# The last h2 rows are scaled by ScalarE and stored ahead of the third expert's weights; later weights follow the first gather; rank products in one pass

## The chip, the cores and the metric

The kernel runs on one core of a Trainium2 chip. The metric is the device time of one execution in microseconds (us); 495.05 us is the median of three timed runs of the kernel before (494.01 to 495.76). The engines are TensorE (PE, with its weight loads as PEld), VectorE (DVE), ScalarE (ACT), GpSimd (POOL) and SyncE (SP, which here only issues DMAs). Each engine works through its own instructions in order and waits for the others by semaphores.

## The reference, cut to what matters

One layer of a streaming encoder is applied to 512 prompt tokens and 64 tokens of a running stream, 576 rows of 1024 numbers. Attention and a recurrence come first, and their outputs go through W_o and are added to x. Then each token picks one group of four experts and two experts in it, and the two experts' outputs are added, weighted:

```python
x = x + jnp.concatenate([att, rec], axis=-1) @ w_o
x = x + hier_moe(rmsnorm(x, norm2_g), w_rg, b_rg, w_re, b_re, w_gate, w_up, w_down)

g_idx = jnp.argmax(g_logits, axis=-1)
e_logits = jnp.einsum('blg,blge->ble', jax.nn.one_hot(g_idx, N_GROUPS, dtype=f32), e_all)
e_top, e_idx = lax.top_k(e_logits, TOP_K)
for e in range(N_EXPERTS):
    y = (jax.nn.silu(h @ w_gate[e]) * (h @ w_up[e])) @ w_down[e]
    out = out + gates[..., e:e + 1] * y.astype(f32)
```

There are 16 experts; w_gate and w_up are 1024 x 256 each and w_down is 256 x 1024, all fp32: 2 MiB of gate and up and 1 MiB of down for one expert.

## The kernel before, in words

The 576 tokens are held as five tiles (NT = 5): t = 0 to 3 have 128 rows, t = 4 has 64. The kernel computes an expert only for the tokens that chose it. For that it writes the normed rows (h2) to a table in HBM (h2_dram, h_rows in the profile), makes a list of token numbers for each expert, and gathers rows by that list into SBUF (xg) with indirect DMAs of POOL. Every expert has 96 slots in the list, so that four experts fill three blocks of 128 rows; a turn is three blocks (PER = 3, UNROLL = 4), and there are four turns.

The stretch that the change touches lies between the last products with W_o and the first products of the experts. Its steps, with the names in the code:

- Each tile has its sum of squares taken by ACT (second_norm), its statistic made by POOL (rstd(1, t)), and its normed rows by DVE (make_h2). For the last tile DVE does this in two steps. scale_h2 multiplies by the gain only, and signals h2_ready; scale_rows multiplies by the statistic later, and signals h2_ready again. In between PE turns the unscaled rows (turn_h2), ACT copies them to h2T (h2T_half, two copies for the last two tiles), and PE multiplies them with the router's weights (route); take_logits then applies the statistic to the logits.
- DVE's pick(t) makes from the logits which two experts a row has. PE's rank_before and rank_own count, with products of ones, how many rows ahead of a row chose the same expert; this is the row's slot. DVE's mark_slots(t) makes a one-hot row of it, and PE's slots_of(t) sums, over all tiles, the token numbers into their slots. DVE's fill writes the lists as integers (table_tok), one column for each block, and signals table_ready for each column.
- PE's rank products are fp32 products; in the profile each such product is two instructions (x2). mark_slots of the last tile waits until the totals over all tiles (two more products behind rank_own(4)) are done too.
- SP stores the rows with store_h2(t), and loads experts' weights into four slots (expert(slot, e, first, last): parts 0 and 1 are gate and up, part 2 is down). Its order around the change: gate and up of expert 0; the store of t = 3; a state; gate and up of expert 1; gate and up of expert 2, once W_o's products are done (out_ready); the store of t = 4; gate and up of expert 3; and, once the first gather has landed (gathered[0]), the four down parts. In the later turns a slot's weights are loaded when PE is done with the slot's last ones (gu_ready, y_ready).
- POOL clears xg once W_o's products are done, loads the final gain (gf) and waits for the stores of all five tiles and for table_ready. Then it starts the first three gathers. In the kernel before, ACT's squares of the last tile are written into xg as scrap, so the clear stands behind them.
- PE does 30 products that nobody reads (decay_m by itself, 256 columns) before it waits for the first gather; then it turns the gathered rows (turn_half), multiplies them with gate and up (L2085), and so on, block after block.

## Time and profile before

| what | value |
|---|---|
| timed runs, median (lowest to highest) | 495.05 us (494.01 to 495.76) |
| profiled execution, first to last instruction (its span; it has no timing of its own beside it) | 489.9 us |
| median of the timed runs less that span | 5.15 us |
| granted PE clock, mean over the span | 0.958 |
| PE busy, DVE, ACT, POOL | 90%, 51%, 32%, 19% of the span |
| chain that ended last | PE 78%, DVE 10%, DMA 6%, ACT 3% |
| HBM read and written | 85.75 MB and 11.80 MB |

The page says how busy each engine was and which chain of work ended last. A group of instructions is named by line, engine, operation and tiles (written <- read); the line numbers are those of the kernel before. The timeline gives start, duration, engine, line, operation, operands, and in brackets how long the engine had been idle and who let it go. A row of a DMA engine's issue (SPq, or POOL's DMA) shows the time of issuing; when the data has landed is another view.

### The profile page before, as it was taken

How to read it: one execution, taken by the hardware profiler on the slowest of the kernel's cores; microseconds unless marked ns; L12 is line 12 of the kernel's file. 1: busy time of each engine (PE TensorE's matmuls, PEld its weight loads, DVE VectorE, ACT ScalarE, POOL GpSimd, SP SyncE). 2: the span in 40 equal slices, each digit the busy share in tenths (PEclk: the TensorE clock that was granted, in tenths of full speed). 3: DMA queues.
4: the chain of work that ended last, by engine and by line, in shares of the span. 5: the costliest groups of instructions: out<-in, count | busy, mean ns of one | idle time of the engine just before them, and what ended most of it. 6: DMA issues, size and time to landing. Idle time of an engine off the chain costs nothing.

```text
span 489.9 us, 7956 instructions
## 1 busy us (share of the span) xinstructions
PE 440.4 (90%) x3093; PEld 304.1 (62%) x3093; DVE 250.1 (51%) x597; ACT 156.5 (32%) x355; POOL 91.9 (19%) x156
## 2 busy tenths in 40 slices
PE   6999899999999999999999989799999999998200
PEld 5879799887999678778888868333333433433000
DVE  4877715378568436776756468333312112111086
ACT  6664540375244653832413230111011111111021
POOL 4239100201000001010100023201211122122044
PEclk9999999999999999999999995999999999999755
DMA  8905401303000940051011099999999999950394
GB/s 299 224 16 174 172 9 26 146 1 137 36 2 9 255 153 1 22 173 44 0 44 66 1 349 418 343 415 343 397 372 399 424 413 417 416 212 34 122 343 180
DMA packets 31823, 93.18 MB, mean 190 GB/s; under 512 B 8969, under 2 KB 12177, under 8 KB 25649
## 3 DMA queue, kind: packets, MB, share of 16 engines
q1 hardware_dynamic: 27728, 82.81, 46.4%
q0 software_dynamic: 4064, 9.97, 5.3%
q8 instruction: 19, 0.31, 0.3%
q14 instruction: 12, 0.09, 0.1%
HBM read 85.75 MB, written 11.80 MB: 199 GB/s over the span
## 4 chain that ended last, share of the span: by engine, by line
PE 78%; DVE 10%; DMA 6%; ACT 3%; issue 1%; POOL 1%; SPq 0%; POOLq 0%; DVEq 0%; ACTq 0%
PE ps L2085 17%; PE ps L2064 8%; PE ps L1733 8%; PE ps L1735 7%; PE ps L1734 7%; PE ps L1946 3%; PE ps L2039 3%; PE ps L1948 3%; PE ps L1947 3%; DMA pair<-y_pairs 2%; DVE x L1664 2%; PE ps L1971 2%; DMA h_rows<-s_buf 1%; PE ps L1779 1%; ACT s_buf L927 1%
## 5 line engine op out<-in xcount | busy, mean ns | idle before, releaser
L2085 PE MATMUL ps<-we_gu,xT 128*32 128x512 f32 x768 | 84.9, 594 | 0.7 <-ACT xT L1038 0.6
L2085 PEld LDWEIGHTS ps<-we_gu,xT 128*32 128x32 f32 x768 | 24.5, 110 | 52.3 <-issue 50.2
L1733 PE MATMUL ps<-hT_hi,w_hi 128*128 128x288 f32 x160 | 48.5, 303 | 1.6 <-DVE w_lo_q L1108 0.8
L2064 PE MATMUL ps<-we_d,hhT 128*32 128x512 f32 x384 | 43.5, 592 | 1.3 <-DVE hhT L1649 1.3
L1640 DVE TENSOR_TENSOR hh<-sg,ps 128x256 f32<-128x256 f32 x12 | 5.1, 421 | 70.3 <-ACT sg L1054 70.3
L1733 PE MATMUL ps<-w_hi,hT_hi 128*128 128x512 f32 x96 | 38.8, 405 | 0.1
L1734 PE MATMUL ps<-w_lo,hT_hi 128*128 128x512 f32 x96 | 37.5, 390 | 0.0
L1733 PEld LDWEIGHTS ps<-hT_hi,w_hi 128*128 128x128 f32 x160 | 30.1, 188 | 5.0 <-issue 2.5
L1054 ACT ACTIVATE sg<-ps 128x256 f32<-128x256 f32 x12 | 4.6, 384 | 86.6 <-PE ps L2085 86.6
L2064 PEld LDWEIGHTS ps<-we_d,hhT 128*32 128x32 f32 x384 | 13.0, 110 | 29.0 <-issue 29.0
L854 ACT ACTIVATE w_hi<-ring,g_col 128x512 fp32r<-128x512 f32 (+1 forms) x48 | 28.7, 678 | 0.1
L1735 PE MATMUL ps<-hT_hi,w_lo 128*128 128x288 f32 x96 | 28.3, 295 | 0.0
L1111 DVE SCALAR_TENSOR_TENSOR w_lo<-ring,g_col,w_hi 128x512 fp32r<-128x512 f32 (+1 forms) x40 | 25.4, 701 | 0.0
L1625 DVE COPY y<-ps 128x512 f32<-128x512 f32 x12 | 8.3, 692 | 33.4 <-PE ps L2064 33.4
L1947 PE MATMUL ps<-w_lo,mix_hi 128*128 128x512 f32 x64 | 25.0, 390 | 0.0
L1734 PE MATMUL ps<-hT_lo_a,w_hi 128*128 128x288 f32 x80 | 23.6, 295 | 0.0
L1734 PE MATMUL ps<-hT_lo_b,w_hi 128*128 128x288 f32 x80 | 23.6, 295 | 0.0
L732 POOL COPY qbd<-qa 64x256 f32<-64x256 f32 x18 | 8.0, 444 | 80.6 <-PE ps L1779 44.7
L663 POOL TENSOR_SCALAR ms<-osq 128x4 f32<-128x4 f32 (+1 forms) x5 | 1.0, 193 | 110.6 <-ACT logf L956 110.6
L1733 PEld LDWEIGHTS ps<-w_hi,hT_hi 128*128 128x128 f32 x96 | 18.0, 188 | 5.7 <-issue 1.2
L2039 PEld LDWEIGHTS ps<-ident,xg 128*128 128x128 f32 x104 | 12.6, 194 | 13.1 <-issue 10.1
L1734 PEld LDWEIGHTS ps<-w_lo,hT_hi 128*128 128x128 f32 x96 | 18.1, 188 | 3.2
(389 smaller groups left out, 957.7 us busy)
## 6 DMA issues: line engine op xcount, KB each, us to landing
we_gu<-in_w_gate SPq DMA_DIRECT2D x16, 1024.0 KB, 9.2
we_gu<-in_w_up SPq DMA_DIRECT2D x16, 1024.0 KB, 11.0
we_d<-in_w_down SPq DMA_DIRECT2D x16, 1024.0 KB, 10.5
ring<-in_w_in SPq DMA_DIRECT2D x4, 2048.0 KB, 7.9
pair<-y_pairs SPq DMA_DIRECT2D x8, 512.0 KB, 7.6
ring<-in_w_in SPq DMA_DIRECT2D x3, 1024.0 KB, 8.2
x_first<-in_x_p SPq DMA_DIRECT2D x4, 512.0 KB, 9.8
x<-in_x_p SPq DMA_DIRECT2D x4, 512.0 KB, 3.7
```

The costliest lines, as they stand in the source:

```text
L854: act.activation(w_split(k, w_high(k, c)), w_raw(k, c), ACT.Copy, scale=gain).then_inc(w_hi_done, 1)
L1111: ins = dve.scalar_tensor_tensor(out, w_raw(k, c), g1_col[:, c:c + 1], hi, ALU.mult, ALU.subtract)
L1664: dve.scalar_tensor_tensor(x[0:r, t, :], pair[0:r, t, i * D:(i + 1) * D], gates[0:r, i, t:t + 1], x[0:r, t, :], ALU.mult, ALU.add).then_in ...
L1733: pe.matmul(out, stationary[0], moving[0], start=c == 0, stop=False)
L1734: pe.matmul(out, stationary[0], moving[1], start=False, stop=False)
L1735: last = pe.matmul(out, stationary[1], moving[0], start=False, stop=c == KC - 1)
L1946: pe.matmul(out, mix_hi[:, c, 0:r], w_h, start=c == 0, stop=False)
L1947: pe.matmul(out, mix_hi[:, c, 0:r], w_l, start=False, stop=False)
L1948: last = pe.matmul(out, mix_lo[:, c, 0:r], w_h, start=False, stop=c == KC - 1)
L2039: last = pe.transpose(ps[:, 1 + half, (c % 4) * P:(c % 4 + 1) * P], xg[:, b, c:D:KC], ident[:, :])
L2064: last = pe.matmul(ps[cols, 4 + 2 * (b % 2) + half, :], hhT[:, f, cols], we_d[u][:, f, 512 * half:512 * half + 512], start=f == 0, stop=f ...
L2085: last = pe.matmul(ps[cols, 0, :], xT[:, c, cols], we_gu[u][:, :, c, :], start=c == 0, stop=c == KC - 1)
```

## The change

Eight things are edited. On SP, the store of t = 4 moves in front of expert 2's gate and up, and expert 3's gate and up move behind the wait for the first gather and the first two down parts. On ACT, the scaling of the last 64 rows is done into a buffer of its own (h2_rows), by a Copy with the statistic as scale, behind h2T_half(4); it signals rows_ready, for which the store waits. DVE's scale_rows is gone, and take_logits(4) waits for the statistic itself. ACT's squares of t = 4 go to scrap of their own (squares_last), its copies of t = 4 to a second h2T (h2T_last). POOL's clear of xg stands ahead of the last statistic, and the loads of gf wait for one signal less. On PE, turn_h2(4) stands in the middle of route(3), and two sets of eight products that nobody reads are added. The tiles of the rank products (ones, earlier, before, both) are of type fp32r, so that each product is one pass. mark_slots(4) no longer waits for the totals, and PE does these behind slots_of.

```diff
             def store_h2(t):
-                sp.wait_ge(h2_ready, t + 1 if t < NT - 1 else NT + 1)
-                sp.dma_start(h2_dram[tok(t), :], h2[0:rows_of(t), t % 2, :]).then_inc(h2_stored[t], 16)
+                if t < NT - 1:
+                    sp.wait_ge(h2_ready, t + 1)
+                else:
+                    sp.wait_ge(rows_ready, 1)
+                rows = h2[0:rows_of(t), t % 2, :] if t < NT - 1 else h2_rows[0:rows_of(t), :]
+                sp.dma_start(h2_dram[tok(t), :], rows).then_inc(h2_stored[t], 16)
...
             expert(1, 1, 0, 2)
+            store_h2(NT - 1)
             sp.wait_ge(out_ready, 2 * NT)
             expert(2, 2, 0, 2)
-            store_h2(NT - 1)
-            expert(3, 3, 0, 2)
...
             sp.wait_ge(gathered[0], 16)
-            for u in range(UNROLL):
-                expert(u, u, 2, 3)
+            expert(0, 0, 2, 3)
+            expert(1, 1, 2, 3)
+            expert(3, 3, 0, 2)
+            expert(2, 2, 2, 3)
+            expert(3, 3, 2, 3)
...
-            rstd(1, NT - 1, 1, 1.0 / D, ssq2_ready, rstd2_ready, rows=rows_of(NT - 1))
-
-
             pool.wait_ge(out_ready, 2 * NT)
             pool.memset(xg[:, :, :], 0.0).then_inc(xg_clear, 1)
-
-
-            pool.wait_ge(h2_ready, NT + 1)
+            rstd(1, NT - 1, 1, 1.0 / D, ssq2_ready, rstd2_ready, rows=rows_of(NT - 1))
+
+
+            pool.wait_ge(h2_ready, NT)
...
             h2T_half(NT - 1)
+            act.wait_ge(rstd2_ready, NT)
+            act.wait_ge(h2_ready, NT)
+            act.activation(h2_rows[0:DEC, :], h2[0:DEC, (NT - 1) % 2, :], ACT.Copy,
+                           scale=stats[0:DEC, 4, NT - 1:NT]).then_inc(rows_ready, 1)
...
-                dve.wait_ge(rank_ready, (NT - 2, NT - 1, NT + 1)[max(t - NT + 3, 0)])
+                dve.wait_ge(rank_ready, (NT - 2, NT - 1, NT)[max(t - NT + 3, 0)])
...
-            scale_rows(NT - 1)
             take_logits(NT - 1)
...
+            def idle_products(n, b):
+
+                for _ in range(n):
+                    pe.matmul(ps[:, b, 0:2 * P], decay_m[:, 0, :], decay_m[:, :, :], start=True, stop=True)
+
             out_part(NT - 1, 0, 2 * KC)
             turn_h2(NT - 2)
-            route(NT - 2)
+            idle_products(8, 5)
+            route(NT - 2, 0, KC // 2)
             turn_h2(NT - 1)
+            route(NT - 2, KC // 2, KC)
+            idle_products(8, 2)
             route(NT - 1)
...
             rank_own(NT - 1)
 
+            for t in range(NT - 3, NT):
+                slots_of(t)
             last_rows = rows_of(NT - 1)
             pe.matmul(rank_cols(NT), ones[:, :], before[:, NT - 1, :], start=True, stop=False)
             pe.matmul(rank_cols(NT), ones[0:last_rows, :], both[0:last_rows, NT - 1, :], start=False,
                       stop=True).then_inc(rank_ready, 1)
-            for t in range(NT - 3, NT):
-                slots_of(t)
```

The other edits of type are of one kind: the four tiles are declared F32R, and whoever reads or clears them as plain numbers does so through bitcast(F32).

How the instructions stand in a row now, at three places. SP before, from the first expert's weights to the down parts (we_gu_139 to 142 are the gate and up slots of experts 0 to 3, we_d_143 to 146 the down slots, h_rows the table in HBM):

```order
38 L570 DMA we_gu_139<-in_w_gate 128x2048 [waits k_stored,rec_taken,v_stored,out_stored]
40 L558 DMA h_rows<-s_buf 128x1024 [waits h2_ready]
42 L570 DMA we_gu_140<-in_w_gate 128x2048
44 L570 DMA we_gu_141<-in_w_gate 128x2048 [waits out_ready]
46 L558 DMA h_rows<-s_buf 64x1024 [waits h2_ready]
47 L570 DMA we_gu_142<-in_w_gate 128x2048
49 L570 DMA we_d_143<-in_w_down 128x2048 [waits h2_stored3,h2_stored2,h2_stored4,h2_stored1,gathered0,h2_stored0,out_stored]
50 L570 DMA we_d_144<-in_w_down 128x2048
```

SP now (the same slots are we_gu_141 to 144 and we_d_145 to 148 here, and h_rows<-h_rows is the store from the new buffer):

```order
38 L578 DMA we_gu_141<-in_w_gate 128x2048 [waits k_stored,rec_taken,v_stored,out_stored]
40 L566 DMA h_rows<-s_buf 128x1024 [waits h2_ready]
42 L578 DMA we_gu_142<-in_w_gate 128x2048
44 L566 DMA h_rows<-h_rows 64x1024 [waits rows_ready]
45 L578 DMA we_gu_143<-in_w_gate 128x2048 [waits out_ready]
47 L578 DMA we_d_145<-in_w_down 128x2048 [waits h2_stored3,h2_stored2,h2_stored4,h2_stored1,gathered0,h2_stored0,out_stored]
48 L578 DMA we_d_146<-in_w_down 128x2048
49 L578 DMA we_gu_144<-in_w_gate 128x2048
51 L578 DMA we_d_147<-in_w_down 128x2048
```

The store of the last rows moved ahead of expert 2's weights, and expert 3's weights moved behind the wait for the first gather.

PE before, from the turning of h2 to the first gathered rows (w_route are the router's weights, pt holds h2T, both/earlier/before/ones are the rank products, block_hot and slot_hot the slots, decay_m the products that nobody reads):

```order
1239 L1957 MATMUL ps<-ident,s_buf 128x128 x8
1240 L1971 MATMUL ps<-w_route,pt 128x20 x8
1241 L1957 MATMUL ps<-ident,s_buf 128x64 x8
1242 L1971 MATMUL ps<-w_route,pt 64x20 x8
1247 L1996 MATMUL ps<-both,earlier 128x16
1248 L2030 MATMUL ps<-before,ones 128x16
1249 L2031 MATMUL ps<-both,ones 128x16
1250 L2003 MATMUL ps<-block_hot,slot_hot_a 128x32 x4
1251 L2003 MATMUL ps<-block_hot,slot_hot_b 128x32 x2
1252 L2069 MATMUL ps<-decay_m 128x256 x30
```

PE now, in the same stretch:

```order
1239 L1963 MATMUL ps<-ident,s_buf 128x128 x8
1240 L2026 MATMUL ps<-decay_m 128x256 x8
1241 L1978 MATMUL ps<-w_route,pt 128x20 x4
1242 L1963 MATMUL ps<-ident,s_buf 128x64 x8
1243 L1978 MATMUL ps<-w_route,pt 128x20 x4
1244 L2026 MATMUL ps<-decay_m 128x256 x8
1245 L1978 MATMUL ps<-w_route,pt 64x20 x8
1250 L2004 MATMUL ps<-both,earlier 128x16
1251 L2011 MATMUL ps<-block_hot,slot_hot_a 128x32 x4
1252 L2011 MATMUL ps<-block_hot,slot_hot_b 128x32 x2
1253 L2048 MATMUL ps<-before,ones 128x16
1254 L2049 MATMUL ps<-both,ones 128x16
```

The turning of the last tile moved between the halves of the router products of t = 3, eight idle products went in on either side, and the two totals moved behind the slots.

POOL before, from the statistic of t = 3 to the first gather (stats are the statistics, g_bc receives gf):

```order
86 L664 TENSOR_TENSOR stats<-ms,neghalf 128x1 [waits pool_chain]
87 L663 TENSOR_SCALAR ms<-stats 64x1 [waits ssq2_ready]
88 L664 TENSOR_TENSOR stats<-ms,neghalf 64x1 [waits pool_chain]
89 L745 MEMSET xg 128x3072 [waits out_ready]
90 L750 DMA g_bc<-in_gf 128x512 [waits h2_ready]
```

POOL now:

```order
86 L674 TENSOR_TENSOR stats<-ms,neghalf 128x1 [waits pool_chain]
87 L752 MEMSET xg 128x3072 [waits out_ready]
88 L673 TENSOR_SCALAR ms<-stats 64x1 [waits ssq2_ready]
89 L674 TENSOR_TENSOR stats<-ms,neghalf 64x1 [waits pool_chain]
90 L758 DMA g_bc<-in_gf 128x512 [waits h2_ready]
```

The clear moved ahead of the last statistic, and so no longer waits behind ACT's squares of the last tile.

## Rows read from the trace of the kernel before

**Rows 1.** Chain of waits, 290 to 312 us: start us, us, what.

```profile
294.32 1.06 DVE rt L1384
...
296.09 0.67 DVE s_buf L1343
...
296.77 7.32 DMA h_rows<-s_buf
...
305.12 4.95 DMA xg<-h_rows,table_tok
```

**Rows 2.** Timeline, 296 to 303 us: start us, us, engine, line, what [idle before].

```profile
296.67 0.22 DVE L1361 SCALAR_TENSOR_TENSOR logits<-ps,stats,b_route 64x20 f32<-64x20 f32 x1
...
297.34 0.23 DVE L1380 TENSOR_TENSOR rt<-rt,lower_j 64x80 f32<-64x80 f32 x1
...
298.14 0.16 DVE L1384 TENSOR_SCALAR rt<-rt 64x4 f32<-64x4 f32 x1
...
298.78 0.61 PE L1996 MATMUL ps<-both,earlier 64*128 64x16 f32 x2 [0.42 <-DVEq L1398]
...
300.50 0.18 DVE L1410 TENSOR_TENSOR rt<-picks,ps 64x32 f32<-64x32 f32 x1 [0.70 <-PE ps L2031]
...
301.93 5.37 PE L2069 MATMUL ps<-decay_m 128*128 128x256 f32 x30
302.04 1.56 DVE L1521 TENSOR_SCALAR table_tok<-ps 96x4 int32<-96x4 f32 x9 [0.70 <-PE ps L2003]
```

**Rows 3.** Timeline, 281 to 296 us, the same columns (SPq: an issue on SP).

```profile
281.16 0.33 SPq L570 DMA_DIRECT2D we_gu<-in_w_gate  x1
...
288.84 0.33 SPq L570 DMA_DIRECT2D we_gu<-in_w_gate  x1
...
290.28 1.22 DVE L1337 TENSOR_TENSOR s_buf<-x,g_bc 64x1024 f32<-64x1024 f32 x1
290.69 1.05 ACT L988 ACTIVATE xg<-x 64x1024 f32<-64x1024 f32 x1
...
290.86 1.96 PE L1971 MATMUL ps<-w_route,pt 128*128 128x20 f32 x16 [1.17 <-ACT pt L995]
...
292.69 2.65 POOL L745 MEMSET xg<- 128x3072 f32 x1
...
292.75 0.71 PE L1957 MATMUL ps<-ident,s_buf 64*128 64x64 f32 x8
...
293.50 0.24 DVE L1380 TENSOR_TENSOR rt<-rt,lower_j 128x80 f32<-128x80 f32 x1
...
294.64 1.48 PE L1971 MATMUL ps<-w_route,pt 128*64 128x20 f32 x16 [1.17 <-ACT pt L995]
```

**Rows 4.** Page, DMA issues: out<-in, engine, count, KB each, median us to landing.

```profile
h_rows<-s_buf SPq DMA_DIRECT2D x4, 512.0 KB, 2.7
```

**Rows 5.** Windows: us, busy of PE PEld DVE ACT POOL, PEclk, DMA share, GB/s.

```profile
296.00:302.00 6.00, 5.58 (x25) 5.20 (x23) 4.16 (x19) 0.00 (x0) 1.96 (x3) 0.50 1.00 417
302.00:310.00 8.00, 5.30 (x31) 5.10 (x30) 4.14 (x25) 0.23 (x1) 3.12 (x3) 0.79 0.96 365
340.00:380.00 40.00, 39.99 (x361) 15.40 (x354) 10.05 (x33) 5.54 (x11) 7.33 (x12) 1.00 0.98 386
```

**Rows 6.** DMA issues near 305.1 and 307.9, us to landing.

```profile
xg<-h_rows,table_tok POOLq DMA_INDIRECT x1, 5.0
...
xg<-h_rows,table_tok POOLq DMA_INDIRECT x1, 4.1
```

**Rows 7.** A down weight: its issue, us to landing, and its first use.

```profile
379.05 12.93 SPq L570 DMA_DIRECT2D we_d<-in_w_down  x3
...
we_d<-in_w_down SPq DMA_DIRECT2D x1, 1024.0 KB, 16.8
...
399.24 3.62 PE L2064 MATMUL ps<-we_d,hhT 128*32 128x512 f32 x32
```

**Rows 8.** Page, 40 slices of 12.2 us: busy tenths of the DMA engines.

```profile
DMA  8905401303000940051011099999999999950394
```

More of the change, by code:

```diff
@@ L141, in program @@
         ident = place("ident", [P, P])
-        ones = place("ones", [P, P])
-        earlier = place("earlier", [P, P])
+        ones = place("ones", [P, P], F32R)
+        earlier = place("earlier", [P, P], F32R)
         decay_m = place("decay_m", [P, 2, P], F32R)
@@ L166, in program @@
         logits = place("logits", [P, NT, NG + NE])
-        before = place("before", [P, NT, NE])
+        before = place("before", [P, NT, NE], F32R)
         rk = place("rk", [P, NT, 2])
@@ L295, in program @@
         picks = at("picks", [P, NT, 2, NE], F32, kout_at)
-        both = at("both", [P, NT, NE], F32, kout_at + NT * 2 * NE * 4)
+        both = at("both", [P, NT, NE], F32R, kout_at + NT * 2 * NE * 4)
         assert NT * 3 * NE <= 2 * KVW
@@ L686, in _ @@
             chain(pool.tensor_copy(tail_m[:, :], made))
-            chain(pool.memset(ones[:, :], 1.0))
-            chain(pool.affine_select(out=earlier[:, :], in_=ones[:, :], compare_op=ALU.is_ge, fill=0.0, base=-1,
+            chain(pool.memset(ones[:, :].bitcast(F32), 1.0))
+            chain(pool.affine_select(out=earlier[:, :], in_=ones[:, :].bitcast(F32), compare_op=ALU.is_ge, fill=0.0, base=-1,
                                      pattern=[[1, P]], channel_multiplier=-1))
@@ L986, in second_norm @@
                     act.wait_ge(h2_turned, t - 1)
-                squares = h2[0:r, t % 2, :] if t < NT - 1 else xg[0:r, 0, :]
+                squares = h2[0:r, t % 2, :] if t < NT - 1 else squares_last[0:r, :]
                 act.activation(squares, x[0:r, t, :], ACT.Square,
@@ L992, in h2T_half @@
                 act.wait_ge(h2_turned, t + 1)
-                act.activation(h2T[:, 0:512], bank(turned_bank(t)), ACT.Copy).then_inc(h2T_act, 1)
+                into = h2T if t < NT - 1 else h2T_last
+                act.activation(into[:, 0:512], bank(turned_bank(t)), ACT.Copy).then_inc(h2T_act, 1)
                 if t >= NT - 2:
-                    act.activation(h2T[:, 512:1024], bank(turned_bank(t) + 1), ACT.Copy).then_inc(h2T_act, 1)
+                    act.activation(into[:, 512:1024], bank(turned_bank(t) + 1), ACT.Copy).then_inc(h2T_act, 1)
             def mix_high(t):
@@ L1360, in take_logits @@
                 else:
+                    dve.wait_ge(rstd2_ready, t + 1)
                     ins = dve.scalar_tensor_tensor(logits[0:r, t, :], ps[0:r, 7, 0:NG + NE], stats[0:r, 4, t:t + 1],
@@ L1392, in pick @@
                 if t == 0:
-                    dve.tensor_copy(before[:, 1, :], both[:, 0, :]).then_inc(picks_ready, 1)
+                    dve.tensor_copy(before[:, 1, :], both[:, 0, :].bitcast(F32)).then_inc(picks_ready, 1)
                 elif t < NT - 1:
-                    dve.tensor_tensor(before[:, t + 1, :], before[:, t, :], both[:, t, :],
-                                      ALU.add).then_inc(picks_ready, 1)
+                    dve.tensor_tensor(before[:, t + 1, :], before[:, t, :].bitcast(F32),
+                                      both[:, t, :].bitcast(F32), ALU.add).then_inc(picks_ready, 1)
                 else:
@@ L1757, in _ @@
                 at_row = ps[:, 6, tok(t)] if t < PROMPT_TILES else ps[:, 5, 0:r]
-                pe.matmul(at_row, ones[0:r, :], pt_flat[0:r, t * P:t * P + r], start=True, stop=True)
+                pe.matmul(at_row, ones[0:r, :].bitcast(F32), pt_flat[0:r, t * P:t * P + r], start=True, stop=True)
             pe.transpose(ps[:, 7, 0:P], kout[:, 0, :], ident[:, :]).then_inc(cache_turned, 1)
@@ L1959, in turn_h2, with route @@
                 last.then_inc(h2_turned, 1)
-            def route(t):
+            def route(t, begin=0, end=KC):
                 r = rows_of(t)
@@ L1969, in route @@
                 pe.wait_ge(state_ready, min(2 * t + 5, 2 * PROMPT_TILES + 1))
-                for c in range(KC):
-                    last = pe.matmul(ps[0:r, 7, 0:NG + NE], h2T[:, c * P:c * P + r], w_route[:, c, :],
+                turned_rows = h2T if t < NT - 1 else h2T_last
+                for c in range(begin, end):
+                    last = pe.matmul(ps[0:r, 7, 0:NG + NE], turned_rows[:, c * P:c * P + r], w_route[:, c, :],
                                      start=c == 0, stop=c == KC - 1)
-                last.then_inc(logits_ready, 1)
+                if end == KC:
+                    last.then_inc(logits_ready, 1)
             for t in range(1, NT):
@@ L2066, in down @@
                 last.then_inc(y_ready, 1)
-            for _ in range(30):
-                pe.matmul(ps[:, 3, 0:2 * P], decay_m[:, 0, :], decay_m[:, :, :], start=True, stop=True)
+            idle_products(30, 3)
             pe.wait_ge(gathered[0], 16)
```

10 lines of the change are left out of this document (4 added, 6 removed).

## Prediction

> **What bounds the kernel now.** I read the page's shares and slices first: PE is busy for 90% of the span and the chain that ended last runs over it for 78%, so time is won only where that chain leaves PE. Then the chain of waits from 290 us on, which shows the one long gap ahead of the experts: DVE scales the last 64 rows of h2 (L1343), their store takes 7.32 us, the first gather starts at 305.12 and lands 4.95 later [rows 1]; only then does PE turn the gathered rows. Then the timeline around this stretch, to see what else would hold the gather: its table of tokens is begun at 302.04 [rows 2], two of nine instructions of 1.56 us in all make its first column (0.35), so it is there at 302.4. The store lands at 296.77 + 7.32 = 304.09. So the store is last by 1.7 us, and the table is next. Last, the windows and landings of the transfers, since the weights share the DMA engines with the gather and feed PE afterwards.
>
> **The change part by part.** t = 3 is the last full tile of tokens, t = 4 the last one, of 64 rows.
>
> *Store.* The scaling leaves DVE and goes to ScalarE, behind its two copies of h2T for t = 4. These ended just before 294.64, when PE's router products of t = 4 were let go by them [rows 3]. They move with turn_h2(4), which PE now does after half of the router products of t = 3: 290.86 + 1.96 / 2 = 291.84 instead of 292.75, 0.91 earlier (its rows are made by 290.28 + 1.22 = 291.50) [rows 3]. So the scaling begins near 293.7; the nearest row, a ScalarE pass over 64x1024, takes 1.05 [rows 3]: 294.75. The statistics were there before the POOL clear at 292.69 [rows 3], which is why DVE's new wait for them costs nothing either, and nothing else on ScalarE waits behind it before the experts. The store's landing lies between 2.7 us (512 KB, median of four, no weights in front) and 7.32 (behind two experts' weights) [rows 1, 4]. Now the weights of experts 0 and 1 are in front: with the store of t = 3 and the state 4.75 MiB, at 417 GB/s [rows 5] 12 us from 281.16, when the first of them is issued [rows 3]; they are through by about 294. I take 3.5: 298.3, with ends of 297.5 and 302.1. Queued behind the waiting store on SP are only the third expert's two transfers; they start 6 us later than before, land near 301, and PE wants them one block of experts later, past 314.
>
> *Table.* Four terms on the chain over DVE.
> 1. The second half of the router products of t = 3 now follows turn_h2(4): logits(3) come later by 0.71 [rows 3].
> 2. POOL's clearing of xg (2.65 us from 292.69 [rows 3]) moves ahead of the last statistics, to where POOL was idle: it needs the same end of W_o's products as the third expert's transfer, issued at 288.84 [rows 3], and so ends at 291.5. It ended at 295.34, and just then a DVE instruction on 4 columns ended that took 1.06 (L1384), where the same line takes 0.16 later [rows 1, 2]. I read that as DVE held by the clear: -0.90.
> 3. The scaling on DVE goes: -0.67 [rows 1].
> So logits(4) would be taken at 296.67 + 0.71 - 0.90 - 0.67 = 295.81 [rows 2]. PE must deliver by then: its second half ends 0.71 after the old end of 292.82, at 293.53. Eight idle products follow: 30 took 5.37 us [rows 2], of which 3.4 at half the clock (the mean of 0.79 in the 8 us from 302 [rows 5]), so they are worth 1.7 + 2.0 = 3.7 us at the full one, 0.122 each, 0.98 for eight: 294.51; the 16 router products take at most their old 1.48 [rows 3]: 295.99. I take 295.95, a gain of 0.7 instead of 0.86. The first eight idle products stand in the 1.17 us in which PE waited for ScalarE before 290.86 and cost nothing; if the clock were halved there they would cost up to 0.8.
> 4. One-pass rank products, and totals behind the slots. DVE waited 0.70 for the totals before it could mark the last slots (300.50) [rows 2]. Now it needs only PE's rank_own(4): 298.78 - 0.7 + at most 0.61 = 298.7, while DVE's marks of t = 3, which ended 0.70 before 300.50, end at 299.80 - 0.7 = 299.1. The wait goes: -0.70.
> The table is begun at 302.04 - 1.4 = 300.64, its first column is there at 301.0. That is later than the store's 298.3: the table is last now.
>
> *Gather.* From the store's landing at 304.09 to the gather's start 1.03 us passed [rows 1]; by that the gather starts at 302.0, 3.1 earlier. It took 5.0 beside the fourth expert's weights, the third gather 4.1 when these were nearly through [rows 6]. These weights now stand behind it, and the third's are in by 301: I take 4.1, with ends of 2.7 (the store without weights, [rows 4]) and 5.0. It lands at 306.1.
>
> *Idle products before the experts.* The 30 began at 301.93 [rows 2]. Now: the slots end near 300.6, two one-pass products (0.3 each) follow, 301.1. With the old 5.37 they end at 306.5, at the full clock after 3.7 at 304.8, at half all through after 7.3 at 308.4. The granted clock was 0.50 from 296 to 302 and came back during them [rows 5]. I take PE free between, 306.2. PE then turns the rows at the later of the two: 306.2 instead of 310.08, **3.9 us earlier**. The rank products of t = 0 to 2 become shorter too, beside DVE's mix_lo for which PE waits next: nothing. The new types add no instruction.
>
> *Experts.* Behind the gather SP now brings 6 MiB instead of 4: the fourth expert's 2.1 MB at 417 GB/s [rows 5] are 5.0 us, by which every later weight is late against PE. The fourth expert itself is needed two blocks after the start, some 20 us, and lands after some 13. The tightest transfer I found is a down weight issued at 379.05, landed 16.8 later at 395.85 and used at 399.24: 3.4 to spare [rows 7]. But the DMA had room before it: 386 GB/s between 340 and 380 against 417 are 40 x (1 - 386 / 417) = 3.0 us [rows 5], which a longer queue fills. 5.0 - 3.0 = 2.0 is less than 3.4: no wait, cost 0, bounds 0 and 1.6.
>
> Sum: -3.9 on the profiled span of 489.9, 486.0. The timed median is 495.05, 5.15 over that span, which I carry over unchanged: **491.1 us**; its own range is 490.4 to 491.9.
>
> POOL's clear now runs beside DVE's x + half (L1276) and x times gain (L1337), both with two inputs in SBUF. In the trace a DVE instruction with two such inputs took 0.24 inside the clear and 0.23 after it [rows 2, 3]. The Trainium skill (GPSIMD Engine Reference, Specifications) states that GpSimd shares its SBUF interfaces with VectorE and contends with instructions in a two-port mode or with two SBUF inputs. The first half agrees with L1384; the second no row shows, and it is the third rival below.
>
> **The rivals.**
> - *The clock holds and the gather is quick.* The added idle products close two gaps of PE ahead of the point where the clock fell. Then the 30 end at 304.8, the slots are some 0.2 shorter, and a gather of 2.7 to 3.5 lands at 304.5 to 305.3: 489.5 to 490.3, say 490.0. Against it: PE stays nearly idle while DVE picks.
> - *The weights bind.* If the 386 GB/s are what the DMA can do beside gathers and scatters, nothing is absorbed and PE waits 5.0 - 3.4 = 1.6: 492.7. For it: the DMA share there was 0.98 already [rows 5].
> - *The clear holds DVE's two-input instructions.* L1337 would start at 291.5 and end at 292.7, turn_h2(4) is back at 292.75 and 0.9 is lost: 492.0. Against it: 0.24 beside 0.23.
> - *The change doesn't free the gather.* The store still takes 7.3, lands at 302.1 and the gather starts at 303.1: 492.2. Against it: the weights behind which it stood are behind it now.
> - *Slower: the longer queue moves less.* With gathers beside weights the DMA made 365 GB/s between 302 and 310 [rows 5]. If it made that wherever the queue is full, PE, which lived on 386 without a wait, would be stretched by 5.8% over the 110 us in which the slices show the DMA busy [rows 8]: 6.3 + 1.6 - 3.9 = +4.0, 499.0. It decides below about 372 GB/s, where the waits pass the gain by 1.5 us. Against it: 417 GB/s with a full queue [rows 5].
>
> **How the numbers follow.** Forecast 0.50, clock and quick gather 0.15, weights bind 0.12, clear 0.03, store 0.04: these are faster by over 0.3% (1.5 us, about what a measurement of this kernel can tell from no change), 0.84. Within it, a gain mostly eaten by waits for weights or by half clock all through (493.4 and up): 0.10. Slower: 0.06. The range runs from 489.6 (a quick gather at full clock) to 493.6.
>
> **What would show it.** Right: DVE's L1384 at 0.16 in both picks; no wait of DVE before the last marks; the store landed by 299 and the first gather at about 302, let go by the table; PE's turn near 306; PE without a DMA wait after it. Wrong: a gather let go by the store; the 30 idle products still running after the gather has landed by over 1 us; PE waiting for we_d or we_gu among the experts.

## The result and the profile after

The changed kernel takes 488.88 us (median of 4 runs, 488.61 to 489.85), the kernel before 494.53 beside it (4 runs, 494.01 to 495.76): ratio 0.9886, 95% interval 0.9864 to 0.9908. The prediction was 491.1 with a range of 489.6 to 493.6: the direction was right, the time lies below the range.

The chain of waits of the changed kernel, to be read against [rows 1, 2] (start us, us, what):

```profile
295.13 0.18 DVE rt L1391
...
296.02 0.15 DVE logits L1368
...
299.89 0.62 PE ps L2011 x2
300.54 0.16 DVE table_tok L1527
...
301.83 4.99 DMA xg<-h_rows,table_tok
...
306.86 0.73 PE ps L2055 x4
```

No store stands in it: the table lets the gather go. The gather starts 3.3 us earlier than the 305.12 of [rows 1], takes as long as it did there (4.99 against 4.95), and PE starts at 306.86.

Its timeline (start us, us, engine, line, operation, operands):

```profile
288.93 2.66 POOL L752 MEMSET xg<- 128x3072 f32 x1 [6.22 <-PE ps L1948]
...
292.76 1.95 POOL L758 DMA_DIRECT2D g_bc<-in_gf  x3
...
293.63 1.14 ACT L1045 ACTIVATE h_rows<-s_buf,stats 64x1024 f32<-64x1024 f32 x1
...
294.80 0.47 SPq L566 DMA_DIRECT2D h_rows<-h_rows  x1
...
301.05 5.68 PE L2026 MATMUL ps<-decay_m 128*128 128x256 f32 x30
306.86 1.16 PE L2055 MATMUL ps<-ident,xg 128*128 128x128 f32 x8
308.26 7.07 PE L2100 MATMUL ps<-we_gu,xT 128*32 128x512 f32 x64 [0.24 <-ACT xT L1051]
315.27 1.16 PE L2055 MATMUL ps<-ident,xg 128*128 128x128 f32 x8
```

The 30 idle products end at 306.73, when the gather lands, so PE stands still for only 0.1 us ahead of its first turns, and the first products run at the full clock. Its transfers issued from 294 to 297 us (the last number is the us to landing):

```profile
we_gu<-in_w_gate SPq DMA_DIRECT2D x1, 1024.0 KB, 8.1
we_gu<-in_w_up SPq DMA_DIRECT2D x1, 1024.0 KB, 10.2
g_bc<-in_gf POOLq DMA_DIRECT2D x2, 128.0 KB, 6.1
h_rows<-h_rows SPq DMA_DIRECT2D x1, 256.0 KB, 5.7
```

Its windows, which answer to [rows 5] (us, busy of PE, PEld, DVE, ACT, POOL, PEclk, DMA share, GB/s):

```profile
296.00:302.00 6.00, 4.00 (x19) 3.59 (x19) 4.67 (x27) 0.00 (x0) 0.17 (x1) 0.70 1.00 364
...
340.00:380.00 40.00, 39.80 (x361) 15.21 (x363) 10.38 (x34) 5.04 (x10) 8.76 (x15) 1.00 1.02 417
```

Between 340 and 380 the DMA engines now move 417 GB/s instead of 386: the room that was there is full. The profiled execution has a span of 486.8 and a time of 488.61, 1.8 more.

### The profile page after: what moved, and what is told of

Read it like the earlier page. It is cut to its first block, busy times and chain, and to the rows that moved or that the text cites. A ratio compares the mean times of both kernels' runs of the same rounds, so it can differ in the third digit from the quotient of the medians.

```text
span 486.8 us, 7968 instructions
## 1 busy us (share of the span) xinstructions
PE 439.7 (90%) x3098; PEld 303.3 (62%) x3098; DVE 248.7 (51%) x596; ACT 157.7 (32%) x356; POOL 91.0 (19%) x156
## 4 chain that ended last, share of the span: by engine, by line
PE 78%; DVE 10%; DMA 5%; ACT 3%; issue 1%; SPq 1%; POOL 1%; POOLq 0%; DVEq 0%; ACTq 0%
PE ps L2100 17%; PE ps L2080 9%; PE ps L1739 8%; PE ps L1741 8%; PE ps L1740 7%; PE ps L1952 3%; PE ps L2055 3%; PE ps L1954 3%; PE ps L1953 3%; DMA pair<-y_pairs 2%; PE ps L1978 2%; PE ps L1785 1%; ACT s_buf L935 1%; DVE w_lo_q L1121 1%; DVE w_lo L1124 1%
## 5 line engine op out<-in xcount | busy, mean ns | idle before, releaser
L1057 ACT ACTIVATE y<-ps 128x512 f32<-128x512 f32 x12 | 7.2, 598 | 39.1 <-PE ps L2080 39.1
```

## The experiments

Three questions were open. What of the gain is the order of SP, and what the shorter chain to the table? What became of the 5.15 us that the prediction put around the span? And why is the gain larger than the earlier start of PE? One theory for the last (theory C of the runs with 48 and with 16 idle products) is that the kernel before lets PE wait for the gather and then runs its next products at a lower clock.

**The kernel before, unchanged, with its own profile.**

> The kernel before, unchanged, to see the span beside the time of each execution. The change won 5.65 us by the timed medians but 3.1 us by the two profiled spans. Theory A (the profiled execution of before was a short one): every execution takes about 1.8 us around its span, as those of the changed kernel do; the spans are then 492 to 494 us and their median is near 492.7, and the true gain in the span is about 5.5. Theory B (something around the span was shortened): spans stay near 490 with 4 to 5 us around them, ratio 1.00 either way.

Measured: 493.69 (492.91 to 495.45, 11 runs) beside 493.77 of the kernel before (29 runs), ratio 1.0002 [0.9989, 1.0015]. Each of its runs takes 1.8 us more than its span, as each run of the changed kernel does, and its spans are 491.1 to 493.7. The execution profiled ahead of the prediction, with 489.9, was thus shorter than all of these eleven, and than the 83 others of the kernel before that were run beside the experiments (490.0 to 494.3); its mean granted clock, 0.958, lies above those of all 94 (0.945 to 0.957). What differs is seen in the timeline of the new profile:

```profile
310.23 1.97 PE L2039 MATMUL ps<-ident,xg 128*128 128x128 f32 x8 [2.38 <-DMA xg<-h_rows,table_tok]
312.13 7.57 PE L2085 MATMUL ps<-we_gu,xT 128*32 128x512 f32 x64
319.63 1.16 PE L2039 MATMUL ps<-ident,xg 128*128 128x128 f32 x8
```

The same stretch of the execution profiled at first:

```profile
310.12 1.16 PE L2039 MATMUL ps<-ident,xg 128*128 128x128 f32 x8 [2.82 <-DMA xg<-h_rows,table_tok]
311.52 7.07 PE L2085 MATMUL ps<-we_gu,xT 128*32 128x512 f32 x64 [0.24 <-ACT xT L1038]
318.52 1.16 PE L2039 MATMUL ps<-ident,xg 128*128 128x128 f32 x8
```

In both PE stands still ahead of the turns, for 2.38 and 2.82 us. In the first profile the turns then take 1.16 and the gate and up products 7.07, as in the changed kernel; in the new one they take 1.97 and 7.57, and the second block's turns come 1.1 later. The granted clock of the window from 310 to 320 (the number before the last two), first in the new profile and then in the first one:

```profile
310.00:320.00 10.00, 9.78 (x75) 3.90 (x76) 4.32 (x15) 2.10 (x3) 0.99 (x1) 0.84 0.95 365
...
310.00:320.00 10.00, 9.64 (x82) 4.23 (x82) 5.09 (x20) 2.86 (x4) 0.98 (x1) 1.00 0.96 367
```

So the gap may cost clock, and in the execution from which the prediction was worked out it did not.

**The changed kernel with SP's old order**: the last rows still scaled by ScalarE, the table's chain still short.

```diff
             expert(1, 1, 0, 2)
-            store_h2(NT - 1)
             sp.wait_ge(out_ready, 2 * NT)
             expert(2, 2, 0, 2)
+            store_h2(NT - 1)
+            expert(3, 3, 0, 2)
...
-            expert(0, 0, 2, 3)
-            expert(1, 1, 2, 3)
-            expert(3, 3, 0, 2)
-            expert(2, 2, 2, 3)
-            expert(3, 3, 2, 3)
+            for u in range(UNROLL):
+                expert(u, u, 2, 3)
```

> The changed kernel with SP's order of before: the last store behind the third expert's weights, the fourth expert's weights ahead of the gather, all else as changed. If the order of the transfers is most of the gain, the store (issued near 294.8) lands 7 us later behind the weights, near 302, the gather starts at 303 beside the fourth expert's weights and the time is 1.2 to 2 us over the changed kernel (490 to 491). If the shorter table chain and the earlier scaling are the gain and the order is nothing, it is within 0.5 us of the changed kernel.

Measured: 494.13 (12 runs), ratio 1.001 [0.9996, 1.0024]. The whole gain is gone, more than was expected. Its store's way to landing:

```profile
h_rows<-h_rows SPq DMA_DIRECT2D x1, 256.0 KB, 10.5
```

A piece of its chain of waits:

```profile
306.20 4.53 DMA xg<-h_rows,table_tok
```

And PE's timeline behind it:

```profile
310.78 1.97 PE L2053 MATMUL ps<-ident,xg 128*128 128x128 f32 x8 [3.78 <-DMA xg<-h_rows,table_tok]
312.68 8.85 PE L2098 MATMUL ps<-we_gu,xT 128*32 128x512 f32 x64
```

The store is issued at 294.65, two us earlier than in the kernel before, and lands at 305.2, no earlier: behind the third expert's weights it only waits longer. The table, ready before 301, is worth nothing then. And PE, whose idle products ended early, stands still for 3.78 us, behind which the turns take 1.97 and the products 8.85 instead of 1.16 and 7.07. The expectation lacked both this and the longer landing.

**The order alone**: the kernel before with SP's new order, the last rows still scaled by DVE.

```diff
+            store_h2(NT - 1)
             sp.wait_ge(out_ready, 2 * NT)
             expert(2, 2, 0, 2)
-            store_h2(NT - 1)
-            expert(3, 3, 0, 2)
...
-            for u in range(UNROLL):
-                expert(u, u, 2, 3)
+            expert(0, 0, 2, 3)
+            expert(1, 1, 2, 3)
+            expert(3, 3, 0, 2)
+            expert(2, 2, 2, 3)
+            expert(3, 3, 2, 3)
```

> The kernel before with one part of the change alone: SyncE issues the last h2 store in front of the third expert's weights and the fourth expert's weights behind the first gather; the last rows are still scaled by VectorE behind the statistics, and the ranks are still two-pass. Theory A (the order frees the gather, and then the table's own chain decides): the store goes at about 296.8 and lands by 302, the table is ready at 302.4 as before, the gather starts at 303.3 and lands 5.0 later at 308.3, PE starts 1.9 earlier than in the kernel before and has a gap of about 1.5 behind its 30 idle products: 491 to 492, half of the change's gain or less. Theory B (only the order counts): 489 to 490. Theory C (both parts are needed, the store lands only behind the expert's weights that are already under way): 493 to 494.

Measured: 490.52 (7 runs), ratio 0.9937 [0.9915, 0.9959], between theories A and B. Its store's way to landing:

```profile
h_rows<-s_buf SPq DMA_DIRECT2D x1, 256.0 KB, 3.1
```

The gather in its chain of waits, and PE's timeline behind it:

```profile
303.55 4.95 DMA xg<-h_rows,table_tok
```

```profile
308.54 1.16 PE L2041 MATMUL ps<-ident,xg 128*128 128x128 f32 x8 [0.63 <-DMA xg<-h_rows,table_tok]
```

The mechanism is that of theory A: the store lands at 299.9, the table decides, the gather takes 4.95. The gap of PE is only 0.6 and the turns take 1.16, as at the full clock. With the run before this gives the four corners: neither part 493.8, the shorter chain alone 494.1, the order alone 490.5, both 488.9. The chain to the table is worth 1.6, and only where the order has taken the store off the gather's path. The two starts of PE, 308.54 and 306.86, are 1.7 apart.

**Is it the queue or the bytes?** Two kernels issue the last store on ScalarE's own DMA queue, so that it stands behind no weights there. In both, the third expert's weights are issued at 289 as in the kernel before. One keeps the fourth expert's ahead of the gather (they follow at once, at 290, where the kernel before issues them behind the store at 297); the other has them behind it, with 24 idle products. The edit that both have:

```diff
+            act.wait_ge(rows_ready, 1)
+            act.dma_start(h2_dram[tok(NT - 1), :], h2_rows[0:DEC, :]).then_inc(h2_stored[NT - 1], 16)
...
-            store_h2(NT - 1)
```

The fourth expert's weights ahead of the gather:

> The changed kernel with the last h2 store issued by ScalarE on its own DMA queue, and SyncE's order otherwise as in the kernel before: the third and fourth expert's weights ahead of the first gather. Theory A (own queue is enough; what the store needs is not to stand behind weights in one queue): the store lands by 302, the table decides, the gather takes about 5 to 7 beside the fourth expert's weights, 488.5 to 490. Theory B (it is the bytes under way that delay store and gather, not the queue): the store takes about 10 as it did when it stood behind the third expert's weights, and the time is that of the kernel before, 493 to 494.

Measured: 494.3 (12 runs), ratio 1.0008 [0.999, 1.0026]: no gain. Its store (last number: us to landing), and the gather in its chain:

```profile
h_rows<-h_rows ACTq DMA_DIRECT2D x1, 256.0 KB, 7.2
```

```profile
303.42 7.18 DMA xg<-h_rows,table_tok
```

The fourth expert's weights behind it:

> The changed kernel with the last h2 store issued by ScalarE on its own DMA queue behind the scaling, so that the third expert's weights are issued about 6 us earlier, and with 24 idle products instead of 30. Theory A (the gather's 5.0 us are the share it loses to the third expert's weights, which now land before it starts): the gather lands in 4.1, PE starts 1 us earlier, 487.5 to 488. Theory B (the 16 DMA engines move the same bytes before the gather ends, whatever the order): the store takes 7 to 10 us beside the weights, the gather starts at its landing rather than at the table, 489 to 491. Theory C (the weights have no slack left): PE waits for the expert's weights and 490 or more.

Measured: 490.92 (7 runs), ratio 0.9938 [0.9916, 0.9961]: slower than the changed kernel. Its store, the gather in its chain, two windows, and a wait of PE (waited for: us in total, times, longest):

```profile
h_rows<-h_rows ACTq DMA_DIRECT2D x1, 256.0 KB, 7.6
```

```profile
303.62 4.26 DMA xg<-h_rows,table_tok
```

```profile
302.00:304.00 2.00, 2.00 (x9) 1.92 (x9) 1.50 (x10) 0.00 (x0) 0.38 (x1) 0.50 0.43 176
304.00:306.00 2.00, 2.00 (x12) 2.00 (x11) 1.82 (x13) 0.00 (x0) 1.70 (x2) 0.50 0.32 57
```

```profile
PE ps L2101 <- DMA we_gu<-in_w_up: 1.6, 1, 1.6
```

From a queue of its own the store takes 7.2 to 7.6 us beside the weights, against 10.5 behind them, and the table lets the gather go in both. But it does so only because the table came late here: the store landed at 302.1 and 302.5, which is behind the first column that the changed kernel has at 300.9. Beside the fourth expert's weights, moreover, the gather itself takes 7.18 and lands at 310.6, where it landed with the store last (310.7). It is the 2 MiB in front of or beside the gather that count, whichever transfer they delay. With them behind, the gather takes 4.26, as theory A said, but the DMA engines are half empty before it lands (176 GB/s from 302 to 304, 57 from 304 to 306), and PE waits 1.6 for weights at 415 us. That is theory C of this run; the store did not become last (theory B), though by only 0.2. The clock, too, fell earlier in both, at 293.5 instead of 298.4, and the table came 1.6 and 1.8 later; this is taken up below. So the 2.3 by which this run's span exceeds that of the changed kernel (489.1 against 486.8) have two parts: PE starts 1.1 later, at 307.93, and the rest is the wait for weights.

The Trainium skill (DMA: Bandwidth & Descriptors, Issuing engines are not separate DMA queues) says that transfers from all issuing engines interleave on the same 16 DMA engines, and that issuing from several engines saves only the time of issuing. The first half agrees with the gather's 7.18 beside the weights; the second does not hold for the store, which came 3 us sooner from its own queue, where issuing takes 0.5.

**Does the gap cost clock?** The kernel before with 48 idle products instead of 30, and the changed one with 16.

```diff
-            for _ in range(30):
+            for _ in range(48):
```

> The kernel before with 48 instead of 30 idle products ahead of the experts, nothing else. Theory C (1.5 to 2 us of the change's gain are PE's clock: before, PE stood idle for 2.4 to 2.8 us between the idle products and the gathered rows, and in most executions the granted clock then fell in the first block of experts): the gap is filled, no execution has a half clock there, and the median is 1.0 to 2.0 us under the kernel before (492 to 492.8). Theory D (the spread of the kernel before comes from its transfers or elsewhere): within 0.5 us of the kernel before, or later by what the added products last beyond the gather.

Measured: 492.82 (12 runs) beside 493.91, ratio 0.9978 [0.9962, 0.9995]. The gather is not earlier (306.31), but PE:

```profile
311.07 1.16 PE L2039 MATMUL ps<-ident,xg 128*128 128x128 f32 x8 [0.60 <-DMA xg<-h_rows,table_tok]
312.47 7.07 PE L2085 MATMUL ps<-we_gu,xT 128*32 128x512 f32 x64 [0.24 <-ACT xT L1038]
```

The second block's turns begin at 319.48, against 319.63 in the unchanged kernel's profile, although this gather lands 0.8 later.

And in the other direction:

```diff
-            idle_products(30, 3)
+            idle_products(16, 3)
```

> The changed kernel with 16 instead of 30 idle products ahead of the experts. Theory C: PE ends them near 304.4, stands idle for 2.4 us until the gather has landed at 306.8, and the clock falls in the first block in some executions: 489.5 to 491, with a wider spread. Theory D: the gather decides, 488.9 as before; 488.7 if the products were last by a little.

Measured: 491.3 (6 runs), ratio 0.9949 [0.9932, 0.9967], 2.4 slower than the changed kernel. PE's timeline:

```profile
306.75 1.97 PE L2055 MATMUL ps<-ident,xg 128*128 128x128 f32 x8 [2.12 <-DMA xg<-h_rows,table_tok]
308.65 7.55 PE L2100 MATMUL ps<-we_gu,xT 128*32 128x512 f32 x64
```

The gather lands at the same time as in the changed kernel, yet the turns take 0.81 and the first gate and up products 0.48 longer, nearly the amounts of the unchanged kernel's profile. Of these 1.3 us, 0.9 are left when the second block's turns begin (316.13 against 315.27), since a wait of 0.24 for ScalarE goes. The span is 2.1 longer in all; 0.4 more are longer waits for ScalarE's copies later, and 0.8 lie behind the last block's turns, for no reason that is shown here. Theory C of these two runs holds in both directions. The gaps of 3.78 in the run with SP's old order and of 2.19 in the one with the fourth expert's weights ahead (turns 1.97, products 8.85 and 7.76) agree. There is one exception: the gap of 2.82 in the first profile of the kernel before was not followed by a lower clock.

**The clear of xg behind the last statistic again.**

```diff
+            rstd(1, NT - 1, 1, 1.0 / D, ssq2_ready, rstd2_ready, rows=rows_of(NT - 1))
             pool.wait_ge(out_ready, 2 * NT)
             pool.memset(xg[:, :, :], 0.0).then_inc(xg_clear, 1)
-            rstd(1, NT - 1, 1, 1.0 / D, ssq2_ready, rstd2_ready, rows=rows_of(NT - 1))
```

> The changed kernel with POOL's clear of xg behind the last statistic, as before. If the clear holds DVE's one-input instruction on 4 columns (L1391 here), that line takes about 1.0 us again in the pick of t = 3, the table is 0.8 to 0.9 us later and so is the gather: 489.7 us. If that slow instruction had another cause, or PE's 30 idle products are last anyway, 488.9 and the line stays at 0.17.

Measured: 488.85 (6 runs), ratio 0.9913 [0.9893, 0.9934], the time of the changed kernel. Its timeline:

```profile
290.18 1.22 DVE L1350 TENSOR_TENSOR s_buf<-x,g_bc 64x1024 f32<-64x1024 f32 x1
...
292.59 2.65 POOL L753 MEMSET xg<- 128x3072 f32 x1
...
294.98 0.29 DVE L1391 TENSOR_SCALAR rt<-rt 128x4 f32<-128x4 f32 x1
```

The instruction that the clear held for 1.06 in [rows 1] is held until the clear's end here too (295.24), but that is 0.29, since the split of the router products has put it 0.7 later. Moving the clear bought nothing.

**The loads of gf behind the first gathers**, to keep them from the store and from the gather.

```diff
-            for b, cols in enumerate((slice(0, 512), slice(512, 768), slice(768, D))):
-                pool.dma_start(gf_bc[:, cols], io["gf"][cols].partition_broadcast(P)).then_inc(stored[b], 16)
             pool.wait_ge(xg_clear, 1)
...
                 gather(s, table_tok[:, s:s + 1])
+            for b, cols in enumerate((slice(0, 512), slice(512, 768), slice(768, D))):
+                pool.dma_start(gf_bc[:, cols], io["gf"][cols].partition_broadcast(P)).then_inc(stored[b], 16)
```

> The changed kernel with the three loads of the final gain issued behind the first three gathers. If the first gather took 5.0 us because the third expert's weights, delayed by these loads, still moved beside it, the weights are in 1.2 us earlier, the gather takes 4.2 to 4.6, but PE's 30 idle products end at 306.7 anyway: 488.7 us, 0.1 to 0.2 less. If the gather takes 5.0 by itself, nothing changes: 488.9.

Measured: 493.44 (12 runs), ratio 0.9991 [0.9973, 1.0009]: nearly all is lost. A window of it while the gather runs:

```profile
302.00:307.00 5.00, 5.00 (x28) 5.00 (x28) 2.58 (x16) 0.23 (x1) 4.39 (x6) 0.59 0.56 170
```

And PE's timeline at a later block:

```profile
342.71 8.77 PE L2100 MATMUL ps<-we_gu,xT 128*32 128x512 f32 x64 [1.26 <-DMA we_gu<-in_w_up]
```

The DMA engines were half idle while the gather ran (0.56), and the loads then stood among the weights. PE waits 1.3 for weights at 342.7, and the 64 products behind the wait take 8.77 instead of 7.07, together 3.0 us. This profile is of the fastest of the twelve executions, 491.21; the 2.2 from there to the median have no row. The changed kernel has no such wait, but hardly any room either. What the loads cost the store shows here too; without them it lands in 4.1 (the last number):

```profile
h_rows<-h_rows SPq DMA_DIRECT2D x1, 256.0 KB, 4.1
```

**The two-pass ranks again, totals ahead of the slots.**

```diff
-        ones = place("ones", [P, P], F32R)
+        ones = place("ones", [P, P])
...
-                dve.wait_ge(rank_ready, (NT - 2, NT - 1, NT)[max(t - NT + 3, 0)])
+                dve.wait_ge(rank_ready, (NT - 2, NT - 1, NT + 1)[max(t - NT + 3, 0)])
```

The other tiles of the ranks, and PE's order of totals and slots, go back in the same way.

> The changed kernel with the rank products in fp32 (two passes) and the totals ahead of the last slots, as before. By the prediction's fourth term DVE waits 0.7 us again before it marks the last slots, the table and the gather are 0.7 later: 489.6. If the two-pass products also delay the last slots, 490.2. If the table isn't what lets the gather go, 488.9.

Measured: 489.67 (7 runs), ratio 0.9933 [0.9906, 0.9959]. DVE waits again before it marks the last slots:

```profile
299.53 0.18 DVE L1417 TENSOR_TENSOR rt<-picks,ps 64x32 f32<-64x32 f32 x1 [0.68 <-PE ps L2047]
```

The table is begun at 301.07 instead of 300.54, and the gather at 302.36. It takes 4.67, so that only 0.2 reach PE, whose turns begin at 307.07. The median is 0.8 slower than that of the changed kernel. That is close to the 0.7 of the term, but the intervals of the two ratios overlap, and three of the seven runs were 491.4 to 492.6, more than any term here explains.

**Without the split of the router products and without the 8 + 8 idle products.**

```diff
-            idle_products(8, 5)
-            route(NT - 2, 0, KC // 2)
+            route(NT - 2)
             turn_h2(NT - 1)
-            route(NT - 2, KC // 2, KC)
-            idle_products(8, 2)
             route(NT - 1)
```

> The changed kernel with PE's order of before between the output products and the slots: the router products of t = 3 undivided, turn_h2(4) behind them, neither set of eight idle products. By the prediction's terms the scaling on ScalarE begins 0.9 us later, the store lands 0.9 later and is last again by about 0.4; the table itself moves by 0.2 at most: 489.3 to 489.6. If the eight idle products matter by the clock of the rank products and slots, up to 0.3 more. If the split is worth nothing: 488.9.

Measured: 490.47 (6 runs), ratio 0.9937 [0.9917, 0.9958], 1.6 slower, one us more than expected. PE's timeline:

```profile
292.82 0.98 PE L1963 MATMUL ps<-ident,s_buf 64*128 64x64 f32 x8
294.98 1.89 PE L1978 MATMUL ps<-w_route,pt 128*64 128x20 f32 x16 [1.18 <-ACT pt L1004]
```

The clock falls at 293 here, so the turning of the last rows takes 0.98 and the last router products 1.89, where the changed kernel takes 0.71 and 1.11. The table is begun at 301.50, about 1.0 later, where at most 0.2 were expected. The store lands at 300.4 and so is not last again. The gather lands at 307.0, yet PE's turns begin only when its own 30 idle products end, at 307.9, 1.0 later than in the changed kernel; and PE waits 0.6 for weights once later, which the changed kernel does not.

**An attempt at more**: 10 further idle products in the 1.5 us that PE waits for the last picks, and 40 instead of 30 at the end.

```diff
             rank_before(NT - 1)
+            idle_products(10, 2)
             pe.wait_ge(picks_ready, NT)
...
-            idle_products(30, 3)
+            idle_products(40, 3)
```

> The changed kernel with 10 more idle products where PE waits 1.5 us for the last picks, and 40 instead of 30 behind the slot tables. Theory A (the clock fell at 298.4 because PE stood still just before): the last rank and slot products run at the full clock, the table is ready 0.4 to 0.8 us earlier, the gather and PE's start with it: 488.0 to 488.5. Theory B (PE's clock falls here whatever is put into that wait, as it fell at 293 in the version without the split although PE was busy then): the 40 products last 6.5 to 8 us instead of 5.7, and the time is 489 to 491.

Measured: 491.36 (489.26 to 493.63, 12 runs), ratio 0.9963 [0.9942, 0.9985]. Two windows of its profile, and PE's timeline:

```profile
298.00:300.00 2.00, 1.30 (x6) 1.07 (x6) 1.61 (x7) 0.00 (x0) 0.00 (x0) 0.74 0.81 295
300.00:302.00 2.00, 2.00 (x8) 1.91 (x9) 1.30 (x9) 0.00 (x0) 0.15 (x1) 0.50 1.00 406
```

```profile
301.07 7.13 PE L2026 MATMUL ps<-decay_m 128*128 128x256 f32 x40
```

Theory B, with a time just above its range: the clock falls between 298 and 300 as without them, the last slot products are no faster, and the 40 products end at 308.2, 1.3 behind the start that PE had. The spread of 4.4 us among its runs has no explanation here; in four of the twelve the time is 2.4 to 3.1 over the span instead of 1.8. No version beat the changed kernel.

## Why the prediction was wrong

*The store.* The scaling began at 293.63 and took 1.14, the store went at 294.80: as worked out (293.7, 1.05, 294.75). Its landing took 5.7, not 3.5. The step left out the loads of gf: they no longer wait for DVE's scaling, so POOL issues 512 KB at 292.76 instead of 297.06, now ahead of the store. Where they come behind it, in the two runs with the clear late and with the loads late, the store took 4.1, so that they cost 1.6. And the weights of experts 0 and 1 were not through by 294: in the run with the clear late the DMA engines still moved 410 GB/s from 294 to 295 and 295 GB/s in the us after. In the run with the order alone, where the store goes two us later and finds them idle (16 GB/s from 296 to 297), it took 3.1. It landed at 300.5, past the 299 that the prediction names as a sign, and so was still not last, but with little to spare.

*The table.* Logits(4) are taken at 295.94 (295.95 worked out), the table is begun at 300.54 (300.64), the gather starts at 301.83 (302.0). The sum held, but not as it was worked out. PE's router products, which were to set 295.95, ended at 295.71 (294.60 + 1.11); DVE's own chain was last. In it the 0.90 for moving the clear was not a gain of its own: with the split, the held instruction comes where the old clear is all but over, and the run with the clear late takes logits(4) at 295.91. Without the move the sum would have come out too, to within 0.1 or 0.2. Of the 0.70 for the totals, the wait is there again with the two-pass ranks (0.68), and 0.53 of it reaches the table.

*The gather.* It took 5.0, not 4.1. The third expert's weights were to land near 301; they landed at 303.4 and 306.2 (8.1 and 10.2 from their issue), and so were beside the gather most of the way. Without the loads of gf, which had delayed them, the gather took 4.6; with the third expert's weights issued at 289, and little left of them, 4.26. That is 0.7 of the start of PE, 306.86 instead of 306.2, and the change is worth 3.2 there instead of 3.9.

*The idle products* began at 301.05 and took 5.68 (301.1 and 5.37).

*The experts.* No wait of PE for weights: right. The room of 3.0 us in the transfers is filled, 417 against 386 GB/s. The rival "the weights bind" did not come, but is near: two experiments that left the DMA engines idle for a few us had waits of 1.3 and 1.6. The slower rival needed less than 372 GB/s.

*The clear beside DVE.* The multiplication by the gain, with two inputs in SBUF, takes 1.22 where the clear runs beside it and 1.22 where it doesn't. The rival's price did not show. The Trainium skill (GPSIMD Engine Reference, Specifications) names contention of GpSimd with DVE instructions that have two SBUF inputs; beside this clear none is seen. L1350 in the changed kernel, inside the clear (288.93 to 291.59):

```profile
290.34 1.22 DVE L1350 TENSOR_TENSOR s_buf<-x,g_bc 64x1024 f32<-64x1024 f32 x1
```

*The sum.* The forecast is 489.9 - 3.9 + 5.15; the measurement, in the same terms, is 489.9 - 3.1 + 2.1, since the profiled span of the changed kernel is 486.8 and its median lies 2.1 over that. The step that failed is the line "5.15 over that span, which I carry over unchanged": it was 3.05 too much. The -3.9 was 0.8 too much, mostly by the gather, and hid part of it; the difference is the 2.2 between forecast and time.

Of the 5.15, 1.8 lies around every span of both kernels. The other 3.35 were the distance of a short execution to the median of three runs, of which some 1.3 is those three runs: the kernel before has medians of 493.4 to 494.0 in the later four comparisons (17 to 29 runs each), not 495.05. The remaining 2.1 is the execution: the median span of the 94 later ones is 492.0, not 489.9. From 493.8 the same -3.9 gives 489.9, inside the range.

That is still 1.0 over the measured time, and behind it stands a term that the sum lacks. In the kernel before PE waits 2.4 to 2.8 for the gather, and behind the wait it may run at the half clock: it did in the later profile, not in the first. In the changed kernel the products last until the gather lands. Against the profile of the unchanged kernel, PE turns the first rows 310.23 - 306.86 = 3.4 earlier, and the second ones 319.63 - 315.27 = 4.4 earlier; the spans differ by 491.1 - 486.8 = 4.3. So the 1.0 is a balance: 0.5 less than forecast at PE's start, 1.0 more by the clock, and 0.6 for which I have no row, as the median gain is 4.9. (The profiled execution of the kernel before is the shortest of its eleven, 0.8 under their median; that of the changed kernel is 0.3 under its own.) How often the kernel before meets the half clock there is not shown, since its other runs have no profile. That 48 idle products, which leave a gap of 0.6, make it 1.1 faster in the median suggests that it mostly does. The mean clocks of the 94 executions don't settle it: 31 at 0.951 have a median of 493.6 us, 26 at 0.955 or 0.956 one of 493.8, and a mean doesn't tell where the clock was low.

## What to carry to other kernels

Where a gather waits for a small store, count the bytes that are issued ahead of both, on whatever queue: here the store in front of 2 MiB of weights and another 2 MiB behind the gather gave 3.3 us together, and shortening the chains to the store and to the table gave nothing until they were moved. When a wait is removed from an engine, list the transfers that this engine issues behind it, since they come earlier too and land on others. And before a median is set against one profiled span, ask whether that execution is a usual one: what the wait before an idle engine costs behind the wait may differ from one execution to the next.

## What was not expected of the hardware

- A store of 256 KB took 3.1 us when it was issued to idle DMA engines, 4.1 while the last of two experts' weights still moved, 5.7 with 512 KB of other loads beside these, 7.2 to 7.6 on its own queue beside weights, and 10.5 behind 2 MiB of weights in one queue.
- Gaps of 2.1, 2.2, 2.4 and 3.8 us on PE were followed by turns of 1.97 instead of 1.16 and products of 7.55, 7.76, 7.57 and 8.85 instead of 7.07; gaps of 0.6, and one of 2.8, by neither.
- The granted clock fell to its lower level (1.2 of 2.4 GHz) at 298.4 in the changed kernel and at 293.5 in the two kernels with ScalarE's queue, though PE does the same work in the same order up to that point, with the same single wait of 0.23 near 291. It also differs between two executions of one kernel: 295.2 in the first profile of the kernel before, 292.7 in the second. Filling the wait at 296.5 didn't keep it. What sets the moment is open; in the two kernels with ScalarE's queue the table came 1.6 to 1.8 us later.
